# 24 unread TensorE products behind the experts' main pairs, in a two-layer hybrid decoder step

**Profiler page.** One profiled execution on the slowest core, in us unless ns is written; L12 is line 12 of the kernel. 1 busy time (PEld: TensorE's weight loads), 2 busy tenths in 40 slices (PEclk: granted clock), 3 DMA queues, 4 the chain that ended last, 5 costly groups with the idle time before them and its releaser, 6 DMA issues. The chain is left out here.

```text
span 1304.9 us, 15327 instructions
## 1 busy us (share of the span) xinstructions
PE 1146.9 (88%) x5821; PEld 579.3 (44%) x5821; DVE 503.2 (39%) x1363; ACT 226.6 (17%) x511; POOL 182.9 (14%) x178
## 2 busy tenths in 40 slices
PE   8999999969999977877999898988999998878772
PEld 6864666635543322225444354545455433222230
DVE  3515756465731211113323143544876221111116
ACT  1211233211211100002311212241112111000000
POOL 0000000000011101103435531120000111111102
PEclk9999999979899988898999998897998999888885
DMA  7510301282589999985967996882917999999905
GB/s 273 204 69 1 134 1 65 74 358 102 226 326 415 420 420 422 420 341 205 391 245 288 385 366 236 317 330 90 421 68 299 368 420 419 420 420 421 387 29 205
DMA packets 84949, 358.91 MB, mean 275 GB/s; under 512 B 13940, under 2 KB 18165, under 8 KB 55174
## 3 DMA queue, kind: packets, MB, share of 16 engines
q1 hardware_dynamic: 63270, 279.63, 53.8%
q0 software_dynamic: 19520, 74.01, 14.8%
q10 hardware_dynamic: 2080, 4.19, 0.8%
HBM read 342.82 MB, written 31.16 MB: 287 GB/s over the span
## 5 line engine op out<-in xcount | busy, mean ns | idle before, releaser
L1856 PE MATMUL ahead_psum<-m_wg,top_xT 128*64 128x512 f32 x672 | 169.8, 654 | 37.1 <-DMA m_wg<-in_moe_w_gate_up 36.2
L1879 PE MATMUL n_psum_m<-m_wd,top_xT 128*64 128x512 f32 x528 | 123.8, 612 | 6.2 <-DMA m_wd<-in_moe_w_down 4.2
L1856 PEld LDWEIGHTS ahead_psum<-m_wg,top_xT 128*64 128x64 f32 x672 | 51.8, 149 | 148.0 <-issue 101.1
L1377 PE MATMUL ahead_psum<-top_wide,top_xT 128*128 128x512 f32 x240 | 112.5, 617 | 3.6 <-DVE top_X L1525 3.6
L1856 PE MATMUL ahead_psum<-top_wide,top_xT 128*64 128x512 f32 x320 | 80.6, 651 | 22.9 <-DMA top_wide<-in_moe_w_gate_up 22.9
L1918 DVE COPY top_xT<-n_psum_t 128x512 f32<-128x512 f32 x31 | 21.4, 691 | 193.4 <-PE n_psum_t L1841 193.4
L1787 POOL DMA_INDIRECT expert_rows<-e_Y,m_dest x33 | 32.8, 994 | 399.2 <-DVE e_Y L1927 384.9
L2262 PE MATMUL cd_psum_ab<-top_wide,top_xT 128*128 128x512 f32 x192 | 85.2, 597 | 0.0
L2106 POOL DMA_INDIRECT cd_kv<-in_cache_kT,top_kpages x64 | 62.0, 968 | 68.4 <-PE cd_psum_d L2304 40.8
L1377 PEld LDWEIGHTS ahead_psum<-top_wide,top_xT 128*128 128x128 f32 x240 | 45.4, 198 | 52.5 <-issue 52.4
L1879 PEld LDWEIGHTS n_psum_m<-m_wd,top_xT 128*64 128x64 f32 x528 | 36.4, 140 | 69.3 <-issue 61.1
(11 more groups left out here) (498 smaller groups left out, 1684.1 us busy)
## 6 DMA issues: line engine op xcount, KB each, us to landing
m_wg<-in_moe_w_gate_up SPq DMA_DIRECT2D x88, 1024.0 KB, 24.8
m_wd<-in_moe_w_down SPq DMA_DIRECT2D x64, 1024.0 KB, 25.9
top_wide<-in_moe_w_gate_up SPq DMA_DIRECT2D x40, 1024.0 KB, 24.9
cd_kv<-in_cache_kT SPq DMA_DIRECT2D x64, 256.0 KB
m_wg<-expert_rows SPq DMA_DIRECT2D x16, 512.0 KB, 6.5
ab_w<-in_ab_w_in SPq DMA_DIRECT2D x2, 2048.0 KB, 11.4
top_wide<-in_ab_w_in SPq DMA_DIRECT2D x2, 2048.0 KB, 7.8
top_wide<-in_ab_w_out SPq DMA_DIRECT2D x2, 2048.0 KB, 8.4
```

What stands on the lines that cost most here:

```text
L1377: last = nc.tensor.matmul(pp[(2 * i + h) % 3][:P, :], mixT[:, k, tok0(t):tok0(t) + P], w[h][:, k, :], start=(k == 0), stop=(k == KD - 1))
L1856: last = nc.tensor.matmul(pg[i % 2][64 * a:64 * a + 64, :], xgT[i % 2][:, j, 64 * a:64 * a + 64], wg[2 * (i % NR) + a][:, j * 512:(j + 1) ...
L1879: last = nc.tensor.matmul(py[n2][64 * a:64 * a + 64, :], hT[:, j, 64 * a:64 * a + 64], wd[2 * (i % NR) + a][:, j * D + n2 * 512:j * D + (n ...
```

**Old kernel.**

| | before |
|---|---|
| median of 3 runs | 1304.07 us (1299.01 to 1311.09) |
| profiled execution | 1306.67 us, span 1304.9 us |
| TensorE matmul busy | 1146.9 us (88%) |
| VectorE, ScalarE, GpSimd busy | 503.2, 226.6, 182.9 us |
| mean granted TensorE clock | 0.933 of full speed |

**Computes.**

```python
def _post_norm(x, sub, g, b):
    return _layer_norm(DN_ALPHA * x + sub, g, b)

def _hier_moe(x, w_coarse, b_coarse, w_fine, b_fine, w_gate_up, w_down):
    ...
    for g in range(N_GROUPS):
        gate_g = jnp.where((grp == g)[:, None], gates, 0.0).astype(x.dtype)
        hg, hu = jnp.split(jnp.einsum('nd,edf->nef', xt, w_gate_up[g]), 2, axis=-1)
        out = out + jnp.einsum('nef,efd->nd', jax.nn.silu(hg) * hu * gate_g[..., None], w_down[g])
    return out.reshape(bsz, t, d)

    for l in range(DEPTH):
        ...                                   # layer 0: GLA + SSD mixer; layer 1: pooling + sparse attention
        xp = _post_norm(xp, mp, ln_g[l, 0], ln_b[l, 0])
        moe = (moe_w_coarse[l], moe_b_coarse[l], moe_w_fine[l], moe_b_fine[l], moe_w_gate_up[l], moe_w_down[l])
        xp = _post_norm(xp, _hier_moe(xp, *moe), ln_g[l, 1], ln_b[l, 1])
```

**Patch.** Between the twelve unread products and the load of the branch value, TensorE waits until VectorE has finished the copies of all 16 pairs, and then does 24 more unread products, in both layers.

```diff
@@ -1905,6 +1905,8 @@
         gate_up(1, 1)
         run(2, main)
         idle_products(nc, C, unread, 12)
+        pe.wait_ge(yc, main)
+        idle_products(nc, C, unread, 24)
         tiles = tiles_of(pe)
         for (lo, hi), least in zip(parts, (0, 2)):
             with pe.If(tiles > least):
```

**After the run.** Slower: a run takes 1.8% more time than it did.

The kernel after took 1328.68 us (median of 4 runs, 1327.4 to 1334.61), the kernel before, run beside it, 1303.21 us (4 runs, 1299.01 to 1311.09). The ratio is 1.0177 with a 95% interval of 1.0143 to 1.0211, which is 18.6 to 27.5 us of 1303.21. The change makes the kernel slower; whether by more than 2% the interval leaves open.

A forecast was written before the change was run, and what follows sets the result against it. The prediction took TensorE as the bound in layer 1 and as the engine that would hold layer 0's barrier after the change. It summed 10.3 + 6.1 = 16.4 us, so 1320.5 us, with a range of 1312 to 1328.

The forecast's parts named there:

- 6.1 in layer 0: End of layer 0: the later barrier less the time given back in the next stage, net about 6 us slower.
- The wait costs nothing: Both layers: VectorE's last copy ends (1248.95, 597.48 us) before the twelve products ahead of the wait do (1253.5, 602.1).
- Layer 1, 10.3 us: End of layer 1: TensorE is the bound, so the 24 products move pair 16, its scatter, barrier and final stage by 10.3 us.
- Layer 0's barrier, 8.6 us: End of layer 0: TensorE, done at about 612.5 us, holds the barrier to about 613.2, some 8.6 us later.
- The refund behind that barrier, 2.5 us: Stage behind layer 0's barrier: GpSimd's second row tile has landed and fewer loads are left, giving back an estimated 2.5 us.
- A higher clock for the next stage's first products gives little: Stage behind layer 0's barrier: little gain, since its length hangs on rows, VectorE and ScalarE; no size given.

**Why the prediction was right about the direction and short on the size.**

The prediction said slower, 1320.5 us (1312 to 1328), as a sum of 10.3 us in layer 1 and 6.1 in layer 0. The time measured is 1328.68 us, 0.7 over the upper end; the ratio of 1.0177 is 23 us (18.6 to 27.5), which makes 1327.2 us of the 1304.07 that the prediction started from. The mechanism was right, and one of the two layers was mis-sized.

- **The wait costs nothing: right.** Old and new products run as one block, 72 records in 15.81 us, with no gap where the wait stands.
- **Layer 1, 10.3 us: right.** The products don't stand between the experts' last operation and the barrier there, since an overflow pair of experts (pair 16) follows them on TensorE. From the first unread product to the end of the span it was 56.83 us before and 67.16 after. With the products in layer 1 alone the same stretch took 67.11 us, and the kernel 1.0066 times the time before (1.0035 to 1.0096).
- **Layer 0's barrier, 8.6 us: too small; it was 10.26.** This is the step that failed. The prediction let the barrier open 0.7 us behind TensorE's last product; it took 2.44 (612.40 to 614.84). What stands in between is TensorE's own: the jump over the code of the further pairs, which it doesn't run here, a branch of 4.77 us that ended 2.0 us behind the last product. The prediction also took 2.5 us of waiting between TensorE's last product and the barrier in the kernel before (602.1 to 604.6), which leaves 1.8 us of slack. Only 0.9 was: TensorE's jump ended 1.2 us behind its last product, it reported to the barrier at 603.4, and GpSimd's DRAIN, the last there, ended at 604.3. That the stretch is 2.4 to 2.5 us in both kernels is chance. After the change TensorE reports 11.1 us later, 10.4 by the products and 0.7 by a longer jump (4.77 instead of 4.10 us; why longer is open), and 0.9 of that is slack.
- **The refund behind that barrier, 2.5 us: too large; it was 0.9.** The first tile that GpSimd pairs was ready early, as forecast: its add ran 1.3 us behind VectorE's first one instead of 4.5. But the prediction also counted on fewer loads behind the barrier, and there were as many: six before, issued from 604.93 us, and six after, from 615.18. So the three tiles that they bring came about as late as before. The last add ran 12.3 us behind VectorE's first, against 12.7. These are the loads in the kernel before, and the timelines of GpSimd in the kernel before and in the kernel after:

```profile
604.93 3.85 SPq L182 DMA_DIRECT2D m_wg<-expert_rows  x6
...
609.08 4.81 POOL L190 TENSOR_TENSOR m_wg<-m_wg 128x1024 f32<-128x1024 f32 x2 [9.86 <-DMA m_wg<-expert_rows]
614.79 2.36 POOL L190 TENSOR_TENSOR m_wg<-m_wg 128x1024 f32<-128x1024 f32 x1 [0.90 <-DMA m_wg<-expert_rows]
617.35 2.37 POOL L190 TENSOR_TENSOR m_wg<-m_wg 128x1024 f32<-128x1024 f32 x1 [0.21 <-DMA m_wg<-expert_rows]
```

```profile
616.14 2.34 POOL L190 TENSOR_TENSOR m_wg<-m_wg 128x1024 f32<-128x1024 f32 x1 [16.96 <-DVE m_wd L198]
621.54 2.36 POOL L190 TENSOR_TENSOR m_wg<-m_wg 128x1024 f32<-128x1024 f32 x1 [3.06 <-DMA m_wg<-expert_rows]
...
627.11 2.36 POOL L190 TENSOR_TENSOR m_wg<-m_wg 128x1024 f32<-128x1024 f32 x1 [0.23 <-DMA m_wg<-expert_rows]
```

- **"A higher clock for the next stage's first products gives little": right, for another reason as well.** They hardly got it. After 15.8 us of products at full clock and 2.4 us of idleness the next stage's first twelve records, unread products themselves, still began at a granted 0.53 and 0.50 of full speed and took 4.52 us, against 4.43 before. The section "What's actually happening" of "TensorE: Matmul & The Clock Gate" in the Trainium skill knows two states only, 1.2 and 2.4 GHz; these rows agree with it (0.50 and 1.00).

The main cause of the outcome: 24 products, 10.3 us of TensorE, stand twice on the path that sets the end. In layer 1 they delay a pair of experts that is still to come, and in layer 0 they make TensorE the last at the barrier, where GpSimd had been. With them in layer 0 alone the kernel took 1.0067 times the time before (1.0041 to 1.0092), with them in layer 1 alone 1.0066 times, and the traces put 10.26 - 0.92 us in one place and 10.33 in the other, 19.7 together. The rest, up to the 20.7 us between the two spans, lies in the stretch between the two layers' ends that the change doesn't touch, and which took 615 to 620 us from one profiled kernel to the next; the 23 us of the ratio agree with 19.7 within their interval. The kernel before itself had a median of 1303.21 us beside the kernel after and of 1308.07 (14 runs) beside the experiments; from the latter, 1328.68 is 20.6 us. No run says more.

What the position is worth was shown by putting the same products behind the branches. In layer 1 they then cost 0.2 us by the trace: they fill TensorE's wait for the scatter, move the barrier by 3.2 us, and give 2.9 back, since the final stage's eight matmul records run at full clock (1.95 and 1.88 us instead of 3.75 and 3.62) and VectorE's waits for them, 0.86 and 2.03 us before, are gone. In layer 0 they cost more than ahead of the branches, since TensorE stopped for another 4.73 us behind its jump, and the kernel as a whole took 1.0105 times the time before (1.0065 to 1.0145).

Still open: why the scatter landed 1.9 us later in the one run without any unread products in layer 0, what TensorE stopped for behind its jump when the products stood there, and whether the products behind the branches of layer 1 alone would gain or lose, which wasn't tried.

**What to carry to other kernels.**

Unread products that are meant to hold the clock are free only where TensorE has slack at the barrier, and slack isn't the time from its last matmul to the barrier. Of the 2.5 us here in the kernel before, 1.2 were TensorE's own jump over code that isn't run, which no view counts as busy, and 0.9 were slack. Wherever a branch on data stands behind the last matmul, read its rows, and the rows of the barrier, before calling an engine early or another the last. And products that end 2.4 us ahead of the work that is to profit gave 0.2 us here at most (twelve records in 4.26 to 4.52 us instead of 4.43).

**What the runs showed of the hardware.**

- A jump over unexecuted code cost TensorE 3.3 to 4.9 us. That long took, in every run and both layers, its branch over the code of pairs 17 and up (4.10 us in layer 0 and 3.32 in layer 1 of the kernel before). The jump over pair 16 alone took 0.23 to 0.37 us, the branch that enters pair 16 took 0.08, and the other engines' branches on the same value 0.03 to 0.07. Products that are queued run on meanwhile: in layer 1, with the products behind the branches, a jump of 3.72 us lay under pair 16's last products and left a gap of 0.20 us; in layer 0 1.23 us of 4.04 showed. The section "Instruction fetch mechanics" of "Runtime: NRT & Kernel Launch" in the Trainium skill says that a taken branch to a target outside the window fetched ahead must wait for its instructions to be fetched. The short and the long jumps agree with that; no run here shows the fetch itself.
- Behind the jump a second stop can follow. With the products behind the branches, TensorE did one product in layer 0 and then idled 4.73 us, with "issue" as the cause. In the kernel before, it idled 6.11 us ahead of the next stage's first product (608.18), 3.6 of them behind the barrier; with 24 more products ahead of the jump, or with none at all, there was no such stop (614.84 and 606.73). What makes the difference is not shown.
- GpSimd's DRAIN at layer 0's barrier took 2.6 us in the kernels before and after and in the run without unread products in layer 0, and where no engine came later, it held the barrier.
- The clock of the next stage in layer 0 fell behind an idle stretch of 2.4 us and not behind one of 0.30. With 0.30 us between the unread products and the stage, its twelve records took 2.83 us at a granted clock of 1.00; with 2.4 us they took 4.52 us and began at 0.53. With 2.6 us, in the run with the products in layer 0 alone, the first 1.1 us were still at 1.00, the next 1.8 at 0.54, and the records took 4.26 us.
